# Token loads of a decoder block's start: parts queued behind their weight pieces, third block's tokens moved up and split in halves

**Trace summary.** How to read it: one execution, slowest core, us unless ns; L and a number is a source line. 1 busy time by engine, 2 the same in 40 slices (tenths; PEclk the granted TensorE clock), 3 DMA queues, 4 the chain that set the end, 5 groups by cost and what they waited for, 6 DMA issues and landing times.

```text
span 390.8 us, 5410 instructions; the slowest of 8 cores (385.7 to 390.8 us)
## 1 busy us (share of the span) xinstructions
PE 365.5 (94%) x1960; PEld 309.8 (79%) x1960; DVE 300.0 (77%) x391; ACT 243.2 (62%) x367; POOL 76.7 (20%) x88
## 2 busy tenths in 40 slices
PE   6699999999999797999998998999789999999996
PEld 6699999999984366888877887778567888888884
DVE  1575665465555797889999987978978999998892
ACT  2547454364424466577687965785578888787870
POOL 2314253686231320003135013000000000000000
PEclk9699999999999999999999999999999999999999
DMA  6991333456797997789699993599999999999501
GB/s 119 297 309 40 111 148 81 135 204 180 221 267 259 247 271 242 197 260 266 164 295 334 261 292 108 146 296 336 327 320 335 317 332 319 329 347 324 200 2 54
DMA packets 32998, 90.79 MB, mean 232 GB/s; under 512 B 3587, under 2 KB 6828, under 8 KB 32716
## 3 DMA queue, kind: packets, MB, share of 16 engines
q1 hardware_dynamic: 30428, 85.20, 70.1%
q10 hardware_dynamic: 2544, 5.24, 5.1%
HBM read 87.80 MB, written 2.11 MB: 230 GB/s over the span
## 4 chain that ended last, share of the span: by engine, by line
PE 46%; DVE 24%; DMA 9%; POOL 7%; ACT 6%; issue 4%; SPq 4%; ACTq 0%; DVEq 0%; POOLq 0%
PE psum L624 14%; PE psum L625 13%; PE psum L626 13%; DVE w_lo L1348 8%; DMA xt_slot_landed<-in_x_feat 4%; PE psum L855 3%; DMA w_landed<-in_w_in 3%; POOL head_rstd L1029 3%; DVE pt L1309 2%; ACT w_hi L1105 2%; DMA row_slot<-in_x_rows 2%; DVE stat L1459 2%; SPq L904 1%; POOL decay L1058 1%; SPq L899 1%
## 5 line engine op out<-in xcount | busy, mean ns | idle before, releaser
L1348 DVE TENSOR_TENSOR w_lo<-w_landed,w_hi 128x1024 fp32r<-128x1024 f32 (+2 forms) x126 | 152.3, 1241 | 22.0 <-ACT w_hi L1105 20.7
L1105 ACT ACTIVATE w_hi<-w_landed 128x1024 fp32r<-128x1024 f32 (+2 forms) x127 | 130.1, 1053 | 30.7 <-PE psum L626 15.7
L624 PE MATMUL psum<-w_hi,xt_slot_hi 128*128 128x384 f32 x168 | 55.1, 328 | 0.3 <-DVE xt_slot_lo L1339 0.3
L625 PE MATMUL psum<-w_lo,xt_slot_hi 128*128 128x384 f32 x168 | 54.2, 323 | 0.0
L626 PE MATMUL psum<-w_hi,xt_slot_lo 128*128 128x384 f32 x168 | 54.1, 322 | 0.0
L624 PE MATMUL psum<-w_hi,xt_own_hi 128*128 128x512 f32 (+3 forms) x80 | 30.7, 383 | 4.0 <-DVE w_lo L1348 3.3
L1027 POOL TENSOR_SCALAR head_rstd<-head_ssq 128x8 f32<-128x8 f32 (+1 forms) x14 | 8.2, 585 | 131.9 <-DVE head_ssq L1382 131.9
L624 PEld LDWEIGHTS psum<-w_hi,xt_slot_hi 128*128 128x128 f32 x168 | 32.0, 191 | 1.0 <-DVE xt_slot_lo L1339 0.7
L626 PEld LDWEIGHTS psum<-w_hi,xt_slot_lo 128*128 128x128 f32 x168 | 32.0, 191 | 0.0
L625 PEld LDWEIGHTS psum<-w_lo,xt_slot_hi 128*128 128x128 f32 x168 | 32.0, 191 | 0.0
L625 PE MATMUL psum<-w_lo,xt_own_hi 128*128 128x512 f32 (+3 forms) x80 | 29.3, 367 | 0.0
(11 more groups left out here) (252 smaller groups left out, 768.9 us busy)
## 6 DMA issues: line engine op xcount, KB each, us to landing
w_landed<-in_w_in SPq DMA_DIRECT2D x38, 512.0 KB, 6.1
w_landed<-in_w_mlp_up SPq DMA_DIRECT2D x32, 512.0 KB, 18.4
w_landed<-in_w_mlp_down SPq DMA_DIRECT2D x32, 512.0 KB, 19.2
w_landed<-in_w_mem_kv SPq DMA_DIRECT2D x8, 512.0 KB, 9.0
w_landed<-in_w_out SPq DMA_DIRECT2D x8, 512.0 KB, 10.4
w_landed<-in_w_in SPq DMA_DIRECT2D x7, 516.0 KB, 12.5
row_slot<-in_x_rows SPq DMA_DIRECT2D x7, 512.0 KB, 8.3
xt_slot_landed<-in_x_feat SPq DMA_DIRECT2D x6, 512.0 KB, 5.3
```

Of the source, the lines that this page charges most:

```text
L624: mm(out, a_hi, b_hi, start=first, stop=False)
L625: mm(out, a_hi, b_lo, start=False, stop=False)
L1105: copy = lambda out, src, **scale: nc.scalar.activation(out, src, ACT.Copy, **scale)
L1348: tt(lo, landed, hi.bitcast(F32), ALU.subtract).then_inc(w_lo_done, 1)
```

**Timings so far.**

- measured time: 395.17 us, median of 3 runs (394.07 to 405.8)
- profiled execution, its own time: 392.91 us
- span of its slowest core (core 1): 390.8 us; the eight cores 385.7 to 390.8
- busy on core 1: PE 365.5 us (94%), VectorE 300.0 (77%), ScalarE 243.2 (62%), GpSimd 76.7 (20%)
- chain that ended last, by engine: PE 46%, DVE 24%, DMA 9%, POOL 7%, ACT 6%
- DMA moved: 90.79 MB, mean 232 GB/s

**Reference program.**

```python
h = rmsnorm(x, g_mix[layer])                       # x (1, 1024, 1024)
proj = h @ w_in[layer]                             # (1024, 5896)
qa, ka, va, qf, kf, vf, fl, qm, gl = jnp.split(proj, SPLIT_POINTS, axis=-1)
kf = rmsnorm(kf.reshape(B, S, 8, 64), kn_fox[layer])
log_f = jax.nn.log_sigmoid(fl + b_forget[layer])
yf = forgetting_attention(qf, kf, vf, log_f) @ w_o_fox[layer]
...
x = x + merged @ w_out[layer]                      # merged: three gated attention branches
hm = rmsnorm(x, g_mlp[layer])
x = x + jnp.square(jax.nn.relu(hm @ w_mlp_up[layer])) @ w_mlp_down[layer]
```

**Modification.** Parts 1 of the tokens of blocks 0 and 1 (k = 2, 3) are no longer issued from ScalarE's queue at the start, but from the sync queue ahead of weight piece 2; parts 2 and 3 move from ahead of pieces 2 and 4 to ahead of pieces 4 and 6. The tokens of block 2 are issued ahead of row block 1 and of three small tensors (b_forget, the bucket table, rel_bias) instead of behind them. And the "x" step of block 2, which multiplies by the gain and splits into high and low parts, is done as two steps of four k each, still behind one transfer of the whole block. "bias_prep" keeps its place ahead of both.

```diff
-    tl += [("rows", 0), ("rows", 1), ("bias_prep",), ("x", 2), ("rows", 2), ("kv", 0, 5), ...]
+    tl += [("rows", 0), ("rows", 1), ("bias_prep",), ("x", 2, 0), ("x", 2, 2), ("rows", 2), ("kv", 0, 5), ...]
...
+        X_HALF = [slice(k, k + KD // 2) for k in range(0, KD, KD // 2)]
+
         def x_part(j, part=3):
 
+            if j == 2:
+                return X_HALF[part // 2], nth("x", j, part)
             return (X_PART[part], nth("x", j, part)) if j < 2 else (slice(0, KD), nth("x", j))
...
-                        if k == 0 or (j < 2 and k % 2 == 0):
+                        if k == 0 or (j < 2 and k % 2 == 0) or (j == 2 and k == KD // 2):
                             pe.wait_ge(x_lo, x_part(j, k // 2)[1])
...
                 for n in range(1, SLOTS):
-                    if n in (2, 4):
-                        load_first(1 + n // 2)
+                    if n in (2, 4, 6):
+                        load_first(n // 2)
                     load_piece(n)
                 load_rows(0)
+                load_x(2)
                 load_rows(1)
                 sp.dma_start(b_forget[:], ...).then_inc(small_landed, 16)
                 sp.dma_start(hot, io["bucket_table"]).then_inc(small_landed, 16)
                 sp.dma_start(rel[0:BUCKETS], io["rel_bias"]).then_inc(small_landed, 16)
-                load_x(2)
                 load_rows(2)
...
-                for part in range(2):
-                    for j in range(2):
-                        ks = X_PART[part]
-                        nc.scalar.dma_start(xt(j).landed[:, ks], io["x_feat"][j][:, ks]).then_inc(xt_first[j][part], 16)
+                for j in range(2):
+                    ks = X_PART[0]
+                    nc.scalar.dma_start(xt(j).landed[:, ks], io["x_feat"][j][:, ks]).then_inc(xt_first[j][0], 16)
...
-                            tt(part_of[2], part_of[2], gain(G_MIX, ks.stop, P), ALU.mult).then_inc(x_gained, 1)
+                            tt(part_of[2], part_of[2], gain(G_MIX + ks.start, ks.stop - ks.start, P), ALU.mult).then_inc(x_gained, 1)
```

More of the change, by code:

```diff
@@ L220, in make_timeline @@
         tl += [("kv", 0, k), ("kv", 1, k)] + ([] if k not in (0, 2) else [("x", 0, 2 + k // 2), ("x", 1, 2 + k // 2)]) + [("split", k + 3)]
-    tl += [("rows", 0), ("rows", 1), ("bias_prep",), ("x", 2), ("rows", 2), ("kv", 0, 5), ("kv", 0, 6), ("kv", 0, 7), ("kvout", 0), ("ssq", 0)]
+    tl += [("rows", 0), ("rows", 1), ("bias_prep",), ("x", 2, 0), ("x", 2, 2), ("rows", 2), ("kv", 0, 5), ("kv", 0, 6), ("kv", 0, 7), ("kvout", 0), ("ssq", 0)]
     tl += [("kv", 1, 5), ("bias",), ("kv", 1, 6), ("kv", 1, 7), ("dup", 0), ("kvout", 1)]
```

**Forecast.** The prediction watched the chain from block 2's gain to block 0's takeout, about as long as TensorE's work: 4.4 us in place of 3.26, plus 0.2, some 1.3 us on 395.2, about 396.4; it forecast 396.2 us, range 394.0 to 398.6.

**Effect.** Slower: a run takes 0.7% more time than it did.

The change made the kernel slightly slower: the ratio to the kernel before is 1.007, with a 95% interval of 1.0043 to 1.0097, which is 2.8 us on 395.2 (1.7 to 3.8), or about 398.0 us. The forecast was 396.2 us. The median of its nine runs is 399.31 us against 395.02 for the nine of before. In some runs the cores of one die had a lower granted clock, and in one later set of runs cores 4 to 7 had it in every run, so the ratios leave such runs out, and the mean spans "at full clock" leave such cores out.

The account below looks back on a forecast made before the run.

Parts of the forecast that it names:

- The split in halves: Before block 0's takeout: gain, copy, rows becomes gain, copy, subtract, gain, copy, rows, 4.4 us in place of 3.26.
- The earlier landing of the tokens: Block 2's tokens land earlier, but bias preparation on VectorE and row block 1 on ScalarE come first, so nothing uses it.
- The small tensors: At VectorE's wait before block 2's tokens: they land near 32.4 us instead of 31.9, counted as 0.2 us later.
- TensorE's wait would be at the transpose of block 0's keys: In the first 43 us: an earlier TensorE start only lengthens its wait at this transpose, 0.16 us before, if the chain stays.
- The start's gain: At weight piece 0: 256 KB leave its way, so TensorE may start up to about 1 us earlier.
- The rival, everything 2 us earlier, 394.3 us: At the start: loads, splits, small tensors and the chain all move up by 2 us; no separate chance given.
- The sum: Whole kernel: 395.2 us plus 1.3 us for block 0's later takeout, about 396.4 us.

**Why the prediction was right in its direction and short in its size.**

Main cause: block 0 is taken out of PSUM 2.6 us later (36.8 us against 34.15, means of eight cores), and block 2 needs those banks. TensorE therefore idles 2.6 us ahead of block 2, against 0.2 before, and block 0's keys are transposed 3.15 us later, at 44.65 against 41.5 us. The kernel is slower by a factor of 1.007 (1.0043 to 1.0097), about 2.8 us; the forecast was 1.0 us. How the 2.8 us divide between this start and a later wait is not settled, as said below. In what follows the first gain is VectorE's first step on block 2's tokens, and the takeout ScalarE's first copy of block 0 out of PSUM.

- *The split in halves makes the chain longer by 1.1 us.* Right. Gain to takeout went from 3.29 to 4.28 us, and with the tokens split in one step again it was 3.25; the kernel's ratio was then 1.003. ScalarE and VectorE answer each other twice, and both halves wait for the same transfer, so neither could start sooner.
- *The earlier landing of the tokens can't be used, because the bias preparation and row block 1 stand ahead.* Right. With those steps put behind the tokens the first gain came at 28.6 us in place of 32.5; some 0.8 us of that may come from the runs being another set, since the kernel with only the first two blocks' parts moved came at 29.7 us in that set and at 30.5 in the first. The time was not below that of before even so (394.2 against 393.2 us in the mean span of cores 0 to 3).
- *The small tensors add 0.2 us.* Mis-sized. It was supposed that they would land just when the tokens had. In the traces of before and after, the first gain moved by 1.6 us; over three kernels with each order of loads it is 31.7 against 30.7 us, about 1.0 us, and VectorE's waits for these transfers are 0.85 us longer. With the old order and the halves kept, the ratio was 1.003. The 0.2 us was read from core 1 alone, and there the first gain did move by only 0.13 us (32.85 to 32.98); the other cores moved by 0.3 to 3.8.
- *TensorE's wait would be at the transpose of block 0's keys.* This step failed. Block 0's banks are free 2.5 us behind the takeout. On core 1 before, that is 38.6 us, and TensorE, after 3.31 us idle at piece 0 and a low clock behind it, came to block 2 at 38.7, so no wait showed. After the change it was through with block 1 at 37.7 and the banks were free at 39.7. Now this release is the first bound: 2.0 to 3.1 us of waiting on every core. The start's gain was indeed lost, as forecast, but in another wait. What held is that the transpose hangs from the takeout: it came 7.14 us behind it on six cores before and on the three cores after whose clock did not fall.
- *Nothing was put down for the clock.* This failed too. On five of eight cores the granted clock fell from 2.4 to 1.2 GHz for a while behind that idle time, for example to 0.66 in the mean from 40 to 45 us on core 1. With TensorE kept at work on 18 spare transposes the clock stayed at full, and takeout to transpose was 7.14 us on each core in place of a mean of 7.89. That is 0.75 us. The Trainium skill, "TensorE: Matmul & The Clock Gate", Part 1, describes a gate between 1.2 and 2.4 GHz that follows how busy TensorE has lately been. The traces agree: five cores fell to the lower level behind 2.0 to 2.8 us of idle time, and none did where the 18 transposes filled it.
- *The rival, everything 2 us earlier, 394.3 us.* It did not come. With only the first two blocks' parts moved the takeout came at 33.8 us, 0.4 earlier, with 388.7 us against 388.6 in the mean span of cores at full clock; in a second set it came at 32.4 us on cores 0 to 3, whose spans were still 1.1 us above before.
- *The sum, about 396.4 us, and the forecast, 396.2.* The terms add up to 4.4 - 3.26 + 0.2 = 1.34 us, which gives 396.5; no reason was given for the lower number.

The sum of the traces: 1.0 us for the halves, 1.6 for the first gain (of which the order explains about 1.0 and the rest is spread between runs), and a net 0.5 from takeout to transpose, after the 0.75 of the clock, are the 3.15 us. That this is close to the measured 2.8 us is partly luck, as something is lost later as well. With the tokens split in one step the transpose was level with before (41.4 against 41.5 us), and the mean span over cores at full clock was still 1.3 us longer. TensorE's wait for the decay steps, behind a weight piece near 120 us, is 1.6 us in place of 0.6 after the change, 1.5 with the split in one step, and 0.8 to 1.4 in the other runs with the first two blocks' parts moved (cores at full clock, or cores 0 to 3 of the second set). So the moved parts are the suspect; why the wait grew was not tried, and the second set puts their cost at up to 1 us.

**What to carry to other kernels.**

A load moved ahead gains nothing while the steps ahead of its own, in the order of the engine that handles it, still wait for later loads: here a 33-row table stood ahead of a 128x1024 block. Moving the steps as well brought the first use forward but made the table's steps late, and TensorE then waited 0.7 to 1.9 us for those. Splitting a step that two engines pass between them in turn made the chain 1.0 us longer here, where both parts came in one transfer; parts that land apart were not tried. Where one stage gets earlier, look for the next release (a PSUM bank) on every core, not only the wait that one core's trace shows today, and count the clock that an idle stretch costs afterwards.

**What the hardware showed that was not expected.**

- TensorE's clock fell after idle stretches of 2.0 to 2.8 us on five cores (0, 1, 4, 5, 6), and did not after 2.3, 2.7 and 3.1 us on three (7, 2, 3) of the same run. In the other kernels it fell once behind this wait, on a core that had idled 1.84 us, and not on one that had idled 2.23. Length alone did not decide it.
- The same loads in the same order were usable up to 1.5 us apart between runs (means of eight cores): the first gain was at 32.5 us in the changed kernel, at 31.6 us in the one that differed only in spare transposes, issued after that gain, and at 31.0 us in the one that differed only in how the tokens were split from that gain on.
